# Position and constant loads issued by ScalarE's queue in place of SyncE's, weight tiles right behind x on SyncE's queue

### What does this kernel compute?

```python
def dsa_mixer(x, cos_q, sin_q, cos_i, sin_i, w_in, g_cq, w_uq, w_iq, g_ik, b_ik, w_o):
    h = x @ w_in
    c_q, k, v, k_idx, w_idx = jnp.split(h, [...], axis=-1)
    c_q = rms_norm(c_q, g_cq)
    q = (c_q @ w_uq).reshape(B, T, ATT_HEADS, ATT_HEAD_DIM)
    q_idx = (c_q @ w_iq).reshape(B, T, IDX_HEADS, IDX_DIM)
    k_idx = layer_norm(k_idx, g_ik, b_ik)
    q = apply_rope(q, cos_q[:, :, None], sin_q[:, :, None])
    k = apply_rope(k, cos_q[:, :, None], sin_q[:, :, None])
    ...

def first_block(x, positions, ...):
    cos_q, sin_q = rope_tables(positions, ATT_ROT_DIM)
    cos_i, sin_i = rope_tables(positions, IDX_ROT_DIM)
    ...
```

### What does the change do?

SyncE's queue now holds x, then all weight tiles in order, then the stores. The four position loads and the eleven constant loads are issued by ScalarE at the head of its program, ahead of the split of x. Their semaphores, and who waits for them, are the same.

```diff
-        def setup_sp(sp):
+        def setup_loads(act):
 
             def load(to, src):
-                sp.dma_start(to, src, allow_slow_non_contiguous=True).then_inc(c_in, 16)
+                nc.scalar.dma_start(to, src, allow_slow_non_contiguous=True).then_inc(c_in, 16)
...
         @block.sync
         def _(sp):
             sp.dma_start(x_res[:], A["x"][0].rearrange("(t p) d -> p t d", p=P)).then_inc(x_in, 16)
+            for n in range(len(tiles)):
+                load(sp, n)
+            finish_sp(sp)
+
+        @block.scalar
+        def _(act):
             for to, src in ((pos_i, A["positions"][0].rearrange("(t p) -> p t", p=P)),
                             (pos_t, A["positions_2"][0, :].partition_broadcast(P)),
                             (inv24[:], A["inv24"][0, :].partition_broadcast(P)), (inv_t[:], A["inv_t"])):
-                sp.dma_start(to, src, allow_slow_non_contiguous=True).then_inc(pos_in, 16)
-            for n in range(3):
-                load(sp, n)
-            setup_sp(sp)
-            for n in range(3, len(tiles)):
-                load(sp, n)
-            finish_sp(sp)
-
-        @block.scalar
-        def _(act):
+                nc.scalar.dma_start(to, src, allow_slow_non_contiguous=True).then_inc(pos_in, 16)
+            setup_loads(act)
             setup_x_act(act)
             hi_until(act, 2)
             setup_act2(act)
```

More of the change, by code:

```diff
@@ L1998, in _ @@
             sp.dma_start(x_res[:], A["x"][0].rearrange("(t p) d -> p t d", p=P)).then_inc(x_in, 16)
-            for to, src in ((pos_i, A["positions"][0].rearrange("(t p) -> p t", p=P)),
-                            (pos_t, A["positions_2"][0, :].partition_broadcast(P)),
-                            (inv24[:], A["inv24"][0, :].partition_broadcast(P)), (inv_t[:], A["inv_t"])):
-                sp.dma_start(to, src, allow_slow_non_contiguous=True).then_inc(pos_in, 16)
-            for n in range(3):
-                load(sp, n)
-            setup_sp(sp)
-            for n in range(3, len(tiles)):
+            for n in range(len(tiles)):
                 load(sp, n)
@@ L2011, in _ @@
         def _(act):
+            for to, src in ((pos_i, A["positions"][0].rearrange("(t p) -> p t", p=P)),
+                            (pos_t, A["positions_2"][0, :].partition_broadcast(P)),
+                            (inv24[:], A["inv24"][0, :].partition_broadcast(P)), (inv_t[:], A["inv_t"])):
+                nc.scalar.dma_start(to, src, allow_slow_non_contiguous=True).then_inc(pos_in, 16)
+            setup_loads(act)
             setup_x_act(act)
```

### Where does the old version spend its time?

One profiled execution on the slowest core, in us unless ns is written; L12 is line 12 of the kernel. 1 busy time (PEld: TensorE's weight loads), 2 busy tenths in 40 slices (PEclk: granted clock), 3 DMA queues, 4 the chain that ended last, 5 costly groups with the idle time before them and its releaser, 6 DMA issues.

```text
span 1232.2 us, 15620 instructions
## 1 busy us (share of the span) xinstructions
PE 1112.5 (90%) x6548; PEld 961.9 (78%) x6548; DVE 471.4 (38%) x854; ACT 551.1 (45%) x742; POOL 829.6 (67%) x299
## 2 busy tenths in 40 slices
PE   4675999999999966599999998999988898999997
PEld 4564787888889964477888888999988797788886
DVE  7559531114450779952111023260127525111102
ACT  3354544444335455444443425455563533543430
POOL 5243249978849757546987956978486274798880
PEclk9876999999999986699999999999998999999999
DMA  7210165555446530046555544554434143655540
GB/s 260 104 57 1 38 255 189 199 174 182 160 164 234 184 104 1 2 158 230 176 191 185 176 170 155 183 178 165 144 130 171 46 161 137 222 188 187 176 166 35
DMA packets 27952, 185.88 MB, mean 151 GB/s; under 512 B 3630, under 2 KB 4060, under 8 KB 6380
## 3 DMA queue, kind: packets, MB, share of 16 engines
q1 hardware_dynamic: 26156, 178.60, 41.2%
q10 hardware_dynamic: 1728, 6.29, 1.5%
HBM read 183.83 MB, written 1.05 MB: 150 GB/s over the span
## 4 chain that ended last, share of the span: by engine, by line
PE 78%; DVE 14%; ACT 3%; POOL 2%; issue 1%; DMA 1%; DVEq 0%
PE ps L350 24%; PE ps L352 24%; PE ps L351 24%; POOL wl L334 2%; DVE arena L1448 2%; DVE arena L468 1%; DVE arena L1449 1%; ACT wh L330 1%; PE ps L1114 1%; PE ps L1841 1%; DVE arena L1463 1%; PE ps L979 1%; DMA stage<-in_tiles 1%; DVE arena L783 1%; DVE arena L924 1%
## 5 line engine op out<-in xcount | busy, mean ns | idle before, releaser
L334 POOL TENSOR_TENSOR wl<-stage,wh 128x2048 fp32r<-128x2048 f32 x168 | 773.9, 4636 | 306.9 <-ACT wh L330 306.8
L330 ACT ACTIVATE wh<-stage 128x2048 fp32r<-128x2048 f32 x168 | 319.1, 1911 | 95.3 <-DMA stage<-in_tiles 94.3
L350 PE MATMUL ps<-wh,xh 128*128 128x512 f32 (+1 forms) x808 | 306.9, 380 | 18.2 <-POOL wl L334 5.9
L352 PE MATMUL ps<-wh,xl 128*128 128x512 f32 (+1 forms) x808 | 301.2, 373 | 0.0
L351 PE MATMUL ps<-wl,xh 128*128 128x512 f32 (+1 forms) x808 | 301.0, 372 | 0.0
L350 PEld LDWEIGHTS ps<-wh,xh 128*128 128x128 f32 x808 | 155.3, 192 | 48.4 <-issue 5.7
L350 PE MATMUL ps<-xh,wh 128*128 128x256 f32 x628 | 180.0, 287 | 8.6 <-DVE xl L1911 4.1
L351 PE MATMUL ps<-xl,wh 128*128 128x256 f32 x628 | 178.8, 285 | 0.0
L352 PE MATMUL ps<-xh,wl 128*128 128x256 f32 x628 | 178.7, 285 | 0.0
L352 PEld LDWEIGHTS ps<-wh,xl 128*128 128x128 f32 x808 | 155.2, 192 | 26.1
L351 PEld LDWEIGHTS ps<-wl,xh 128*128 128x128 f32 x808 | 155.6, 193 | 24.7 <-issue 0.5
(11 more groups left out here) (338 smaller groups left out, 1136.9 us busy)
## 6 DMA issues: line engine op xcount, KB each, us to landing
stage<-in_tiles SPq DMA_DIRECT2D x168, 1024.0 KB, 4.9
arena<-in_ln_g ACTq DMA_DIRECT2D x4, 512.0 KB, 3.5
arena<-in_ln_b ACTq DMA_DIRECT2D x4, 512.0 KB, 4.7
x_res<-in_x SPq DMA_DIRECT2D x1, 1024.0 KB, 5.1
out<-x_res SPq DMA_DIRECT2D x4, 256.0 KB, 2.0
arena<-in_pre_mix_norm ACTq DMA_DIRECT2D x1, 512.0 KB, 7.9
arena<-in_post_mix_norm ACTq DMA_DIRECT2D x1, 512.0 KB, 3.7
arena<-in_pre_ffn_norm ACTq DMA_DIRECT2D x1, 512.0 KB, 5.0
```

The source lines that it names most:

```text
L330: nc.scalar.activation(wh[:, ring(n), :], stage[:, ring(n), :], ACT.Copy).then_inc(hi_done, 1)
L334: nc.gpsimd.tensor_tensor(wl[:, ring(n), :], stage[:, ring(n), :], wh[:, ring(n), :].bitcast(F32), ALU.subtract).then_inc(lo_done, 1)
L350: mm(out_, lh, rh, start=start, stop=False, skip_group_check=skip)
L352: return mm(out_, ll, rh, start=False, stop=stop, skip_group_check=skip)
```

### How long did it take before?

| what | value |
|---|---|
| time, median of 3 runs | 1232.85 us (1232.03 to 1233.91) |
| the profiled execution: its time, its span | 1234.36 us, 1232.2 us |
| PE busy | 1112.5 us (90% of the span) |
| GpSimd (POOL) busy | 829.6 us (67%) |
| ScalarE (ACT) busy | 551.1 us (45%) |
| VectorE (DVE) busy | 471.4 us (38%) |
| granted TensorE clock, mean | 0.956 of full speed |
| weight tiles (`stage<-in_tiles`) | 168 issues of 1024 KB on SyncE's queue |

### Faster or slower?

New time over old: 1.0016, so close to no change.

The changed kernel takes 1235.19 us (median of 22 runs, 1233.32 to 1238.13), the kernel before 1233.21 us (22 runs on the same chips, 1231.21 to 1235.99). The ratio is 1.0016, with a 95% interval of 1.0009 to 1.0023: 2.0 us slower, between 1.1 and 2.8 us. The profiled execution of the changed kernel took 1234.51 us, with a span of 1232.4 us against 1232.2 before. So this pair of profiles shows only 0.2 us of the 2.0 us, and the difference has to be looked for at the start and followed from there.

What follows compares the result with a forecast made beforehand. The prediction took the start to be bound by one chain from x through xh, xl and the angle reduction to ScalarE's sine. Issues (0.7 us) plus x's delay (0.3 us) gave 1232.85 + 1.0 = 1233.8 us, range 1231.0 to 1236.5.

Steps and rivals of the forecast that it cites:

- ScalarE's issues: Ahead of xh: fifteen issues, 7.2 us, with table load 8.5 us; evictions end at 10.9 against 10.23 us, 0.7 us later.
- expected the constants earlier: At TensorE's start: its wait for the last constant, ending at 19.60 us, falls away; first tile about 1.8 us sooner.
- GpSimd's 13.5 us: Before the sine: VectorE still loses 13.5 us to GpSimd's three subtractions; an earlier GpSimd only overlaps other VectorE operations.
- The 0.3 us for x: At the start: the small position transfers compete with x's load, put at another 0.3 us.
- Rigid shift: Behind the start: everything moves rigidly, since later meetings of VectorE, ScalarE and GpSimd are released by the same events.
- The rival of the prediction: At the start: issues overlap, earlier GpSimd frees VectorE from one blocked operation, 4.5 us: 1228.4 us; chance 0.12 for over 0.2% faster.

Runs made afterwards that it cites:

- the changed kernel's second execution: The changed kernel run once more, unaltered, for a second profiled execution: 1239.74 us.

### Why was the prediction right, and where its reasons were not?

The forecast was 1.0 us slower, 1233.8 us, with a range of 1231.0 to 1236.5. Measured were 2.0 us slower, 1235.19 us. The direction and the range hold, in part by luck: the expected loss was half of the real one, and what it was added up from, ScalarE's issues, was not what cost the time.

**The main cause.** The kernel became slower because the four small position loads land late once the weight tiles follow x at once on the other queue. The last of them, 512 bytes, needed 13.1 us from issue to landing instead of 6.2, and with the tiles held back until the positions were in, 5.5 us. VectorE therefore began its angle work (the reduction of the rotary angles, which ScalarE's sine waits for) at 15.39 instead of 10.87 us, and the sine started 2.05 us late. With the position loads alone on ScalarE's queue and the constants back where they were, the kernel took 1235.98 us against 1233.05, 1.2 to 3.5 us more, no less than with the whole change (1.1 to 2.8 us more). With the constants alone moved it took 1233.96 us (-0.1 to 2.1 us more).

**The step that failed.** The prediction let the position transfers delay x a little, by 0.3 us, and never asked what the tiles do to the position transfers; it put that wait at nothing. It was 4.5 us at the start of the angle work. The prediction even expected the constants earlier; they landed later, and TensorE's first tile started at 24.0 us instead of 19.9. On SyncE's queue the positions had stood ahead of the tiles; on a queue of their own they stood beside them. The Trainium skill says this on its page "DMA: Bandwidth & Descriptors", section "Issuing engines are not separate DMA queues": loads from different engines run on the same 16 DMA engines and interleave, so another issuer saves only issue time. This case agrees, and in numbers: 13.1 us beside tiles, 5.5 us without, both issued by ScalarE.

**Why 4.5 us of lateness cost 2.05 us at the sine.** The prediction said that VectorE loses GpSimd's 13.5 us whatever happens. That held: in both kernels only three of VectorE's operations came through in that time, one per subtraction, and this bounds the damage. With GpSimd held back until the angles were done, the whole angle work ran through in 10.9 us, which shows that GpSimd is what stops VectorE. The three operations that come through leave about 10.3 us of it. Before, VectorE did 2.41 us of that (10.87 to 13.28 us) ahead of GpSimd's first subtraction; GpSimd ended at 26.82 us, and the sine started 7.86 us later, at 34.68. After, it did nothing ahead of GpSimd; GpSimd ended at 26.47 us, 0.35 us earlier (0.26 of it from the earlier tile), and the sine started 10.26 us later, at 36.73. So the loss is 2.41 us of lead minus 0.35 us. A landing still later inside GpSimd's 13.5 us would have cost little more: by an estimate from the same rows at most 0.7 us, what the three operations take when nothing stops them (0.17 us and 0.51 us for the pair). The page "GPSIMD Engine Reference" of the Trainium skill, section "Key points", says that GpSimd shares its SBUF interfaces with VectorE and contends with some of its instructions; the traces agree, and show that the wait is for the end of GpSimd's whole instruction (4.44 us for a 128x24 operation that takes 0.25 alone).

**ScalarE's issues.** The forecast was fifteen issues at 0.43 us and a table load behind them, with the last high part of x (xh) done at 10.9 us: measured were 7.76 us for the end of the issues, a table load of 1.28 us and 11.14 us. The mechanism was right and the size near. The 0.3 us for x came from no row; x took 0.8 us longer (5.9 us instead of 5.1), but ScalarE was busy with issues and table load until 9.07 us, so this was hidden behind them and not added. VectorE was then free 1.2 us later (12.19 us instead of 10.95) and waited for the positions anyway, so this term lay in the shadow of the longer wait. With the positions' delay taken away and all issues left on ScalarE the sine was still 0.85 us late, about the 1.0 us that had been forecast. That kernel's median, though, was 2.1 us above before (interval 0.7 to 3.3), which its one profile, of its fastest execution, does not explain; it stays open.

**Rigid shift.** The prediction let the lateness go through unaltered. In most profiles with the same granted clock between 40 and 85 us it did. At 0.77 to 0.78 of full speed a sine 1.88 us late (positions alone moved) gave a span 2.0 us longer, and one 0.62 us late (constants alone) a span 0.7 us longer; at 0.84 to 0.85 the changed kernel's sine was 2.10 us late and its span 2.4 us longer than before. The exception is the kernel with the tiles held back, whose sine was 0.90 us later than that of before at the same clock (0.84) and whose span was the same, 1230.0 us. Between a lower and a higher clock, the stretch from the sine to the first layer norm differed by 2.0 to 3.6 us, in both kernels. So the first profile of the changed kernel ended only 0.2 us later than the first of before.

Whether the change alters how often the lower clock is granted stays open. Of most runs the mean clock of the whole span is on record: it was 0.949 or 0.950 in 8 of the changed kernel's 22 runs (median 1236.4 us; 1234.5 for the other 14), and in 1 of 28 runs of the kernel before, taken at another time (1235.75 us; 1233.0 for the other 27). Without those runs about 1.5 us remain; the rest of the 2.0 us may be the clock's. With the tiles held back 5 of 12 runs were that low, but they took no longer than the others (medians 1235.1 and 1235.3 us), so this does not explain that kernel's time.

The rival of the prediction, an earlier GpSimd that sets VectorE free (1228.4 us), did not occur: three operations were stopped before and after.

### What carries over to other kernels?

A small load that something waits for is protected by standing ahead of the bulk loads in the same queue; moved to a queue of its own it shares the DMA engines with them and can land later although it is issued earlier. When one engine stops another for a fixed stretch, ask how much work the second had done before that stretch began: that is what a delay can cost. For a difference of a few microseconds, compare a time stamp early in the trace and the medians of many runs; the spans of two executions say little.

### What did the runs show of the hardware?

- A 512-byte load, the last of four on ScalarE's queue (141 KB in all), took 13.1 us to land beside 1 MB loads of SyncE's queue (12.9 us with the position loads alone on ScalarE's queue), against 5.5 us with the 1 MB loads held back.
- While GpSimd ran a subtraction in SBUF, many of VectorE's operations with all operands in SBUF waited for its end, however small: a 128x2 cast took 2.17 us instead of 0.16, a 128x512 operation on two tiles 5.01 us instead of 0.69. Not all did: a maximum search (MAX8) over 128x256 took 0.41 us inside GpSimd's subtractions, 8 times out of 8 in the kernel before. A 128x512 operation that read PSUM took 0.69 us in the middle of GpSimd's work (at 944.65 us of the changed kernel's second execution).
- ScalarE's table load stands in program order: behind fifteen issues it started at 7.79 us instead of 0.74, and the first activation came right behind it, at 9.08 us.
- Two executions of one kernel with the same sine start (34.68 and 34.63 us) were 2.3 us apart at the first layer norm, with granted clocks of 0.78 and 0.84 between 40 and 85 us.
